# Four input buffers and weight blocks begun one by one in the head of a hybrid decoder layer

## The chip, the cores and the metric

The kernel runs on all 8 cores of one Trainium2 chip, the same program on each with its own data. The metric is the device time of the slowest core, in microseconds, as the median of several runs. Profiles come from one execution and show one core, here core 1, the slowest.

## What is computed

One layer of a decoder: the input is RMS-normalised and multiplied by one wide weight matrix; an RWKV-7 branch and an RG-LRU branch work on the columns, gates merge them, an output projection and a residual add follow, then a final RMS norm. The change touches the first two lines of the layer only; the rest is what waits for them.

```python
def mixer_layer(x, sh_prev, s_wkv, conv_buf, h_lru, ...):
    h = rmsnorm(x, norm_g)        # x * rsqrt(mean(x*x) + eps) * g
    z = h @ w_in                  # 2048 -> 10368 columns
    z_sh, z_rg, z_lx, z_lg, z_m = ...
    zs = z_sh + rwkv_mu * (z_prev - z_sh)
    r, k, v, zw, za = ...         # zw, za: 64 columns each (low rank)
    w = -softplus(-(w_decay0 + tanh(zw) @ w_decay_up)) - 0.5
    a = sigmoid(w_iclr0 + za @ w_iclr_up)
    y, s_wkv_new = wkv7_scan(...)
    ...
    out = x + merged @ w_out
```

Each sequence of 2048 tokens is shared by two cores. A core first runs over the 1024 tokens ahead of its own (`xprev`), for the states only, and then over its own 1024 (`xown`), with outputs. 16 single-token rows of running sequences ride along.

## The kernel before

The tokens are worked on in four stretches p of 512: p = 0 and 1 are the first pass (`xprev`), p = 2 and 3 the second (`xown`). A stretch has four input tiles of 128 tokens x 2048 (1 MB each in float32). Eight head pairs per stretch make 32 units; the units of a pass alternate between its two stretches.

What the head of the program does, step by step (a step is a tuple such as `("x", 0, 3)`, and each engine has its own part of it):

- `("x", p, t)`: SyncE loads tile t of stretch p (line 791); ScalarE squares it with a running sum (1203), takes the reciprocal root by logarithm and exponential (1206, 1209) and writes the scaled bfloat16 copy (1211) into `xn`, which has room for the four tiles of one stretch. Each finished tile counts the semaphore `xn` up.
- `("xt", p, k)`, k = 0 to 15: TensorE transposes 128 columns of all four tiles into one psum bank (line 900, four matmuls); VectorE multiplies by the norm's gain and writes it to the transposed input `hTA` (1501). Three banks of psum take turns.
- `("z24", p)`: TensorE multiplies with the weight block of the low-rank columns (926, 16 matmuls), ScalarE scales (1229), VectorE adds the shifted column (1540, 1542, 1548), and `("zl", p)` takes tanh of one half and copies the other (1234, 1235).
- `("z", p, hp, g, q)`: a quarter (four matmuls, line 937) of weight block g (0 for r, 1 for k, 2 for v) of head pair hp. `("sh", ...)` is the eviction with the token shift, on the same ScalarE and VectorE lines as z24.
- `lora` (960, 1246), `kk`, `kks` (TensorE 874: sum over a head; VectorE 1557), `kkr` (1257, 1259), `av`, `km`, `cl`, `ex` and `b2` (1593 to 1598) prepare a unit's scaled operands. `am` (979), `y1` (984), `lx` (1024) and `ly` (1037) then begin the triangular solve in blocks of 64 tokens. `("st", i)` transposes the 16 running rows' states (916).

The order of the work is made by a planner, a list scheduler in the program: `worklist` gives each step's part on each engine a duration and what it comes after, and `planned` lets the engines take the ready step whose place is earliest. Places are numbers, the unit's index plus an offset. The result is one order per engine, written out as the program; the times in it are guesses of the planner.

Two tile buffers, `XT0` and `XT1`, serve the first pass. SyncE issues the load of a tile when the tile two before it has been scaled. The second stretch's tiles can be scaled only when the first stretch's 16 transposes are done, since they share `xn`. The weights come through GpSimd's queue into six block buffers `WB` (`NW = 6`; 1 MB is read, 0.5 MB of bfloat16 written): four blocks first, then the two low-rank matrices (`lora_w`), the gate tables (`GXW`, `GAW`), masks, and two more blocks; each further block waits until its buffer has been read for the last time. Three loads of state rows (`STIN`) follow tile 3 on SyncE's queue. Nearly everything lies in one big array, `ARENA`, at offsets given out by `carve`, where buffers of different stages may share a place.

Of the kernel before, what the change touches and what calls it, by code (L numbers as in the profile page):

```python
# [175 lines left out]
def worklist():  # L176
# [6 lines left out]
    for p in range(4):  # L183
        for t in range(5 if p == 3 else 4):
            st = ("x", p, t)
            back = ("x", p, t - 2) if t >= 2 or p in (0, 2) else ("x", p - 1, t + 2)
            if p >= 2:
                back = ("x", p, t - 1) if t else ("x", p - 1, 3)
            op(st, "S", 5, (back, "A"))
            op(st, "A", 4.5, (st, "S"), (("xt", p, 15) if t == 4 else ("xt", p - 1, 15), "P"))  # L190
        for k in range(16):
            st = ("xt", p, k)
            op(st, "P", 0.35, (("x", p, 3), "A"), banks=[("p", 1, 1, [(st, "D")])])
            op(st, "D", 0.5, (st, "P"))
# [14 lines left out]
    for n in range(32):  # L209
# [40 lines left out]
        if full:  # L250
# [5 lines left out]
        op(of("b2"), "D", 2.1 if full else 1.4, (of("ex"), "A"), (of("km"), "D"), (of("rt", back=2), "D"), (of("tk", 1, back=2), "P"),  # L256
           (of("tk", 0, back=2), "P"), (of("am", 0, 1, back=2), "P"), (of("am", 0, 0, back=2), "P"))
# [77 lines left out]
def planned():  # L335
# [5 lines left out]
    rows += [(z0 + i / 32, st) for i, st in enumerate(xstage(1) + [("z24", 1), ("zl", 1)] + [("st", i) for i in range(5)])]  # L341
# [26 lines left out]
    while any(waiting.values()):  # L368
        front = min(q[0].place for kinds in waiting.values() for q in kinds.values())
# [61 lines left out]
def build():  # L431
# [132 lines left out]

    ARP = [blocks(2048, NCH, 128) for _ in range(2)]
# [12 lines left out]
    STIN = [ARENA[0:NS, states + o:states + o + w] for o, w in ((0, SHW), (SHW, 3072), (SHW + 3072, 1024))]  # L578
# [10 lines left out]
    FG = hflat[:, 3 * D:4 * D]  # L589

# [69 lines left out]
    def program_pool():  # L660
# [24 lines left out]
        for k in range(4):  # L685
            load(k)
# [18 lines left out]
        for k in range(4, NW):  # L705
            load(k)
# [30 lines left out]
    xload, used = {}, [0, 0]  # L737
    for st in plan.steps:
        if st[0] == "x":
            b = st[2] % 2 if st[1] < 2 else 0  # L740
# [33 lines left out]
    def program_sp():  # L774
        sp.dma_start(out=pvec[:], in_=pvec_d[:, :]).then_inc(s("ld_pvec"), 16)
        sp.dma_start(out=flag[:], in_=flag_d[:, :]).then_inc(s("ld_flag"), 16)
        for st in plan.steps:
            k = st[0]
            p = st[1] if len(st) > 1 else 0
            if k == "x":  # L780
                t = st[2]
                b, c = xload[st]
                if p < 2:
                    if c:
                        sp.wait_ge(s("xn"), num("x", p, t) - 1)
                elif num("x", p, t) == 8:
                    sp.wait_ge(s("xn"), 7)
                else:
                    sp.wait_ge(s("xn"), num("x", p, t))
                if t < 4:  # L790
                    sp.dma_start(out=(XT0, XT1)[b], in_=xrows[p][t * 128:(t + 1) * 128, :]).then_inc(s("ld_x%d" % b), 16)
                else:
                    sp.dma_start(out=XT0[0:NS, :], in_=xs_d[:, :]).then_inc(s("ld_x0"), 16)
                if p == 0 and t == 3:
# [63 lines left out]
    def program_pe():  # L858
# [23 lines left out]
        for st in plan.order["P"]:  # L882
# [10 lines left out]
            elif k == "xt":  # L893
# [5 lines left out]
                for t in range(4):  # L899
                    i = pe.transpose(pv_[:, t * 128:(t + 1) * 128], xn[:, t, kk * 128:(kk + 1) * 128], ident_b[:])  # L900
# [1014 lines left out]
```

## Time and profile before

| | |
|---|---|
| Median of 3 runs | 2116.09 us (2110.34 to 2117.74) |
| The profiled execution | 2116.85 us |
| Its span on core 1 | 2115.5 us (other cores 2096.9 to 2110.9) |
| TensorE, matmul busy | 1745.7 us, 83% |
| VectorE busy | 1210.4 us, 57% |
| ScalarE busy | 1059.7 us, 50% |
| GpSimd busy | 168.9 us, 8% |
| DMA: SyncE's queue, GpSimd's queue | 7.0% and 21.1% of 16 engines' span |
| Mean granted TensorE clock, core 1 | 0.923 |

The span is what lies between the first and the last instruction of the core. Busy shares are means over stages that differ; the stretch in question here is the first twentieth. A timeline row gives start, duration, engine, line, operation, what it writes and reads, how many instructions were merged into it, and in brackets how long the engine had been idle and what released it. The granted clock is 1.00 for 2.4 GHz and 0.50 for 1.2 GHz.

### The profile page before, as it was taken

How to read it: one execution, taken by the hardware profiler on the slowest of the kernel's cores; microseconds unless marked ns; L12 is line 12 of the kernel's file. 1: busy time of each engine (PE TensorE's matmuls, PEld its weight loads, DVE VectorE, ACT ScalarE, POOL GpSimd, SP SyncE). 2: the span in 40 equal slices, each digit the busy share in tenths (PEclk: the TensorE clock that was granted, in tenths of full speed). 3: DMA queues.
4: the chain of work that ended last, by engine and by line, in shares of the span. 5: the costliest groups of instructions: out<-in, count | busy, mean ns of one | idle time of the engine just before them, and what ended most of it. 6: DMA issues, size and time to landing. Idle time of an engine off the chain costs nothing.

```text
span 2115.5 us, 60812 instructions; the slowest of 8 cores (2096.9 to 2115.5 us)
## 1 busy us (share of the span) xinstructions
PE 1745.7 (83%) x22959; PEld 937.3 (44%) x22959; DVE 1210.4 (57%) x2516; ACT 1059.7 (50%) x1978; POOL 168.9 (8%) x213
## 2 busy tenths in 40 slices
PE   2686778788788888888787888888776999999998
PEld 1353445445444544444444444444432444444443
DVE  2365776577667668767676858586753212212243
ACT  3677667866675665555556565565452011111122
POOL 1000000000000001011010102020102111100000
PEclk9797999899899999999999999999787999999999
DMA  9213110311021120403122122213023565644343
GB/s 199 70 32 101 32 20 15 94 33 18 17 44 30 22 42 12 72 12 60 24 42 42 32 42 42 42 16 68 12 41 60 99 102 95 100 85 72 96 148 114
DMA packets 65860, 121.49 MB, mean 57 GB/s; under 512 B 39973, under 2 KB 40206, under 8 KB 62302
## 3 DMA queue, kind: packets, MB, share of 16 engines
q0 software_dynamic: 24512, 72.91, 21.1%
q1 hardware_dynamic: 41070, 44.70, 7.0%
q8 instruction: 196, 3.21, 0.6%
q14 instruction: 82, 0.67, 0.1%
HBM read 177.10 MB, written 13.47 MB: 90 GB/s over the span
## 4 chain that ended last, share of the span: by engine, by line
PE 50%; DVE 17%; ACT 16%; issue 14%; DMA 3%; DVEq 1%; ACTq 0%; POOL 0%; SPq 0%; POOLq 0%
PE pb L937 14%; PE pb L1140 11%; PE pb L1173 6%; PE pb L1151 5%; ACT L1397 2%; PE pb L1018 2%; DMA s_ARENA<-xprev 2%; PE pb L874 1%; DVE s_ARENA L1746 1%; PE pb L867 1%; PE pb L998 1%; DVE s_ARENA L1774 1%; ACT s_ARENA L1203 1%; PE pb L1037 1%; DVE s_ARENA L1636 1%
## 5 line engine op out<-in xcount | busy, mean ns | idle before, releaser
L937 PE MATMUL pb<-s_hTB,s_WB 128*128 128x512 bf16 x1536 | 411.5, 400 | 1.1 <-issue 0.9
L1140 PE MATMUL pb<-s_hTB,s_WB 128*128 128x512 bf16 x1024 | 227.5, 380 | 5.7 <-DVEq L1487 5.7
L937 PE MATMUL pb<-s_HA,s_WB 128*128 128x512 bf16 x768 | 210.3, 405 | 2.1 <-DVE s_shc L1542 1.9
L1802 DVE TENSOR_TENSOR s_ARENA<-pb,s_ARENA 128x512 f32<-128x512 f32 (+1 forms) x96 | 48.3, 517 | 274.7 <-PE pb L1151 274.7
L1424 ACT ACTIVATE s_ARENA<-pb 128x512 f32<-128x512 f32 (+1 forms) x96 | 40.6, 458 | 304.1 <-PE pb L1140 304.1
L937 PEld LDWEIGHTS pb<-s_hTB,s_WB 128*128 128x128 bf16 x1536 | 128.9, 101 | 138.5 <-issue 22.6
L1636 DVE CAST s_ARENA<-pb 128x512 bf16<-128x512 f32 x160 | 109.8, 686 | 122.3 <-PE pb L1037 121.6
L673 POOL DMA_DIRECT2D s_WB<-w_in x106 | 56.7, 536 | 1425.3 <-PE pb L867 796.7
L1140 PEld LDWEIGHTS pb<-s_hTB,s_WB 128*128 128x128 bf16 x1024 | 99.1, 98 | 120.6 <-issue 7.7
L1299 ACT CAST s_ARENA<-pb 128x512 bf16<-128x512 f32 x192 | 110.1, 583 | 76.9 <-PE pb L1019 76.4
L1018 PE MATMUL pb<-s_ARENA 64*64 64x128 bf16 x1536 | 107.7, 235 | 43.2 <-ACT s_ARENA L1299 13.8
L1018 PEld LDWEIGHTS pb<-s_ARENA 64*64 64x64 bf16 x1536 | 83.6, 116 | 102.7 <-issue 100.6
L1037 PE MATMUL pb<-s_ARENA 64*64 64x64 bf16 x2560 | 75.6, 201 | 59.6 <-ACT s_ARENA L1299 34.5
L1329 ACT ACTIVATE s_ARENA<-s_Hf,s_DLt 128x64 f32<-128x64 f32 x224 | 78.4, 350 | 79.6 <-DVE s_Hf L1660 78.9
L1660 DVE SCALAR_TENSOR_TENSOR s_Hf<-pb,s_DLt,s_ARENA 128x64 f32<-128x64 f32 x256 | 71.3, 279 | 78.0 <-PE pb L1091 50.2
L1151 PE MATMUL pb<-s_HA,s_ARENA 128*128 128x512 bf16 x512 | 115.6, 379 | 0.0
L1037 PEld LDWEIGHTS pb<-s_ARENA 64*64 64x64 bf16 x2560 | 60.3, 115 | 99.4 <-issue 98.3
L1019 PE MATMUL pb<-s_ARENA,s_ident_b 64*64 64x64 bf16 x1536 | 101.0, 202 | 2.3 <-issue 2.3
L1302 ACT CAST s_ARENA<-pb 128x512 bf16<-128x512 f32 x96 | 55.8, 581 | 85.6 <-PE pb L1024 43.9
L725 POOL TENSOR_TENSOR s_ARENA<-s_I,s_SMP 128x1024 bf16<-128x1024 bf16 x40 | 80.5, 2012 | 221.4 <-PE pb L1109 221.3
L937 PEld LDWEIGHTS pb<-s_HA,s_WB 128*128 128x128 bf16 x768 | 64.8, 101 | 69.3 <-issue 15.0
L1173 PE MATMUL pb<-s_ARENA 128*128 128x512 bf16 (+1 forms) x396 | 91.3, 379 | 1.7 <-DVE s_ARENA L1807 1.7
(253 smaller groups left out, 3525.4 us busy)
## 6 DMA issues: line engine op xcount, KB each, us to landing
s_WB<-w_in POOLq DMA_DIRECT2D x106, 512.0 KB, 5.1
s_ARENA<-xprev SPq DMA_DIRECT2D x8, 1024.0 KB, 11.3
s_ARENA<-xown SPq DMA_DIRECT2D x8, 1024.0 KB, 5.3
s_hTB<-xown SPq DMA_DIRECT2D x8, 1024.0 KB, 5.3
yp<-s_hTB SPq DMA_DIRECT2D x16, 512.0 KB, 3.4
s_ARENA<-wout POOLq DMA_DIRECT2D x11, 512.0 KB, 6.0
s_ARENA<-swkv SPq DMA_DIRECT2D x8, 512.0 KB, 4.4
o_wkvs<-s_ARENA SPq DMA_DIRECT2D x8, 512.0 KB, 7.2
```

The source lines that it names most:

```text
L725: pool.tensor_tensor(out=DG.rearrange("p (s k) -> p s k", k=64), in0=I2[:].unsqueeze(1).broadcast_to([128, NS, 64]), in1=SMP2[:, hp % 3, ( ...
L937: i = pe.matmul(ps(key)[:, 0:PT], lhsT=wt[:, kc, :], rhs=HT[p // 2][:, kc, cols(p)], start=(kc == 0), stop=(kc == 15))
L1018: pe.matmul(o, lhsT=y[r, ch, :], rhs=xin[r, :, ch, :], start=True, stop=False)
L1019: i = pe.matmul(o[:, 1, :], lhsT=ident_b[r, r], rhs=xin[r, 1, ch, :], start=False, stop=True)
L1037: i = pe.matmul(ps(st)[r, ch * 64:(ch + 1) * 64], lhsT=xin[r, 0, ch, :], rhs=y[r, ch, :], start=True, stop=True)
L1140: i = pe.matmul(ps(st, h)[:, 0:PT], lhsT=wt[:, kc, :], rhs=hTB[:, kc, cols(h)], start=(kc == 0), stop=(kc == 15))
L1151: i = pe.matmul(ps(st, h)[:, 0:PT], lhsT=wt[:, kc, :], rhs=src[:, kc, cols(h)], start=(kc == 0), stop=(kc == 7))
L1173: i = pe.matmul(ps(st, cg)[0:m, 0:512], lhsT=MT[:, j, t * 128:t * 128 + m], rhs=w[:, cg * 512:(cg + 1) * 512], start=(j == 0), stop=(j == 15))
L1299: act.copy(out=o[:, :, g * 4:(g + 1) * 4, :], in_=ps(st)[:].rearrange("p (w a m) -> p w a m", w=2, m=64)).then_inc(empty(st), 1)
L1329: act.activation(out=HD[(ch + 1) % 2][:], in_=Hf[:, hp, :], func=AF.Identity, scale=DLtP[n % 3][:, ch + 1:ch + 2]).then_inc(s("hd"), 1)
L1636: dve.tensor_copy(out=YL[(st[3] + 1) % 2], in_=ps(st)[:].rearrange("p (a m) -> p a m", m=64)).then_inc(empty(st), 1)
L1660: dve.scalar_tensor_tensor(out=Hf[:, hp, :], in0=x, scalar=DLtP[n % 3][:, ch:ch + 1], in1=HD[ch % 2][:], op0=ALU.mult, op1=ALU.add).then_i ...
```

## The change

The diff has four parts, all in the head.

- **Tile buffers.** `XT2` and `XT3` are added, in parts of `ARENA` that the first units need later (`early` is the place of `ARP`, `KTP` and `BTP`; `states` that of `TOKP` and what follows). Each tile t of the first pass has its own buffer, and SyncE waits for the tile four before it. The state rows move to the memory of `hTB` and are loaded behind the second stretch's last tile.
- **A second normalised copy**, `xn1`, for stretch 1. ScalarE's wait for stretch 0's transposes falls away for it. Before unit 0 writes its operands (`b2`) VectorE now waits for all eight scaled tiles and for stretch 1's last transpose.
- **The scaling** of the first pass's tiles is done by VectorE (`tensor_scalar` with the per-token factor `rstd`) and no longer by ScalarE. The second pass keeps ScalarE.
- **The weight blocks.** Two are begun at once. Blocks 2 to 5 follow the small loads, each when the tile before it in number has landed: `wait_ge(ld_x1, 16)`, `(ld_x2, 16)`, `(ld_x3, 16)`, `(ld_x0, 32)`; the last is the second stretch's first tile.

The planner's durations and places change with that: stretch 1's tiles get places right behind stretch 0's (-8.9 in place of about -2), and tile steps no longer hold back the place up to which the engines may run ahead.

```diff
@@ worklist
+            if p < 2:
+                op(st, "S", 4.5, (("x", p - 1, t), "D"))
+                op(st, "A", 2.9, (st, "S"))
+                op(st, "D", 2.2, (st, "A"))
+                continue
...
+           *([(("xt", 1, 15), "P"), (("x", 1, 3), "D")] if n == 0 else []),
@@ planned
-    rows += [(z0 + i / 32, st) for i, st in enumerate(xstage(1) + [("z24", 1), ("zl", 1)] + [("st", i) for i in range(5)])]
+    rows += [(-8.9 + t / 32, ("x", 1, t)) for t in range(4)]
+    rows += [(z0 + i / 32, st) for i, st in enumerate(xstage(1)[4:] + [("z24", 1), ("zl", 1)] + [("st", i) for i in range(5)])]
@@ build
+    XT2, XT3 = [ARENA[:, o:o + D] for o in (states + 2 * D, early)]
+    xn1 = ARENA[:, states:states + 2 * D].bitcast(BF16).rearrange("p (t d) -> p t d", t=4)
...
+    STIN = [hflat[0:NS, o:o + w] for o, w in ((0, SHW), (SHW, 3072), (SHW + 3072, 1024))]
@@ program_pool
-        for k in range(4):
+        for k in range(2):
             load(k)
...
-        for k in range(4, NW):
+        for k in range(2, NW):
+            pool.wait_ge(s("ld_x%d" % ((k - 1) % 4)), 16 * ((k - 1) // 4 + 1))
             load(k)
@@ program_sp
                 if p < 2:
                     if c:
-                        sp.wait_ge(s("xn"), num("x", p, t) - 1)
-                elif num("x", p, t) == 8:
-                    sp.wait_ge(s("xn"), 7)
+                        sp.wait_ge(s("xn"), num("x", p, t) - 3)
...
-                if p == 0 and t == 3:
+                if p == 1 and t == 3:
@@ program_act
-                elif p:
+                elif p >= 2:
                     act.wait_ge(*filled(("xt", p - 1, 15)))
...
-                act.wait_ge(s("xr"), xi + 1)
-                act.activation(out=dst[0:m, :], in_=src[0:m, :], func=AF.Identity,
-                               scale=rstd[0:m, c:c + 1]).then_inc(s("xn"), 1)
+                if p >= 2:
+                    act.wait_ge(s("xr"), xi + 1)
+                    act.activation(out=dst[0:m, :], in_=src[0:m, :], func=AF.Identity,
+                                   scale=rstd[0:m, c:c + 1]).then_inc(s("xn"), 1)
@@ program_dve
+            elif k == "x" and p < 2:
+                t, xi = st[2], num(*st)
+                dve.wait_ge(s("xr"), xi + 1)
+                dve.tensor_scalar(out=(xn, xn1)[p][:, t, :], in0=(XT0, XT1, XT2, XT3)[t], scalar1=rstd[:, xi:xi + 1],
+                                  scalar2=None, op0=ALU.mult).then_inc(s("xn"), 1)
...
+                if n == 0:
+                    dve.wait_ge(s("xn"), 8)
+                    dve.wait_ge(*filled(("xt", 1, 15)))
```

How the planner's result moves is seen on two engines. First TensorE, from its first instruction on. Before, stretch 0's 64 transposes, z24, two whole weight blocks, the low-rank product, and then stretch 1's transposes:

```order
L900 MATMUL pb<-s_ident_b,s_ARENA 128x128 x64
L926 MATMUL pb<-s_HA,s_WB 128x512 x16
L937 MATMUL pb<-s_HA,s_WB 128x512 x32
L960 MATMUL pb<-s_LW,s_lora_w 128x512 x2
L900 MATMUL pb<-s_ident_b,s_ARENA 128x128 x44
L874 MATMUL pb<-s_ARENA,s_onesblk 128x512
L900 MATMUL pb<-s_ident_b,s_ARENA 128x128 x20
L926 MATMUL pb<-s_HA,s_WB 128x512 x16
L916 MATMUL pb<-s_ident_f,s_ARENA 128x16 x57
L979 MATMUL pb<-s_ARENA 64x64 x16
L937 MATMUL pb<-s_HA,s_WB 128x512 x4
L984 MATMUL pb<-s_ARENA 64x64 x16
```

Now (909 is the transposes' line, 935 that of z24, 946 of the weight quarters, 969 of the low-rank product, 882 of the head sum, 925 of the state rows, 988 and 993 of the first masked products):

```order
L909 MATMUL pb<-s_ident_b,s_ARENA 128x128 x64
L935 MATMUL pb<-s_HA,s_WB 128x512 x16
L909 MATMUL pb<-s_ident_b,s_ARENA 128x128 x4
L946 MATMUL pb<-s_HA,s_WB 128x512 x4
...
L969 MATMUL pb<-s_LW,s_lora_w 128x512 x2
L909 MATMUL pb<-s_ident_b,s_ARENA 128x128 x8
L882 MATMUL pb<-s_ARENA,s_onesblk 128x512
L935 MATMUL pb<-s_HA,s_WB 128x512 x16
L925 MATMUL pb<-s_ident_f,s_hTB 128x16 x57
L946 MATMUL pb<-s_HA,s_WB 128x512 x12
L988 MATMUL pb<-s_ARENA 64x64 x16
L993 MATMUL pb<-s_ARENA 64x64 x16
```

The transposes of stretch 1 have moved ahead of the two weight blocks and alternate with their quarters (the left-out rows are the other seven quarters and their transposes), and three quarters of the next block stand ahead of the first masked product.

Then VectorE, from its first work on tiles. Before, 16 evictions of transposes in one piece, z24's shift, those of two weight blocks, and stretch 1's evictions with the scan (1586) and the head sum's (1557) between them:

```order
L1501 TENSOR_SCALAR s_HA<-pb,s_pvec 128x512 x16
L1540 SCALAR_TENSOR_TENSOR s_ARENA<-pb,s_pvec,s_ARENA 128x511
L1542 COPY s_shc<-pb 128x1
L1548 SCALAR_TENSOR_TENSOR s_ARENA<-s_shc,s_pvec,s_ARENA 128x1
...
L1501 TENSOR_SCALAR s_HA<-pb,s_pvec 128x512 x11
L1586 SCALAR_TENSOR_TENSOR s_ARENA<-s_segmask,s_ARENA 128x512
L1557 TENSOR_SCALAR s_ARENA<-pb 128x512
L1501 TENSOR_SCALAR s_HA<-pb,s_pvec 128x512 x5
```

Now (1514 is the scaling of a tile, 1521 the eviction of a transpose, 1560 the shift's first row):

```order
L1514 TENSOR_SCALAR s_ARENA<-s_ARENA,s_rstd 128x2048 x4
L1521 TENSOR_SCALAR s_HA<-pb,s_pvec 128x512 x4
L1514 TENSOR_SCALAR s_ARENA<-s_ARENA,s_rstd 128x2048
L1521 TENSOR_SCALAR s_HA<-pb,s_pvec 128x512 x4
L1514 TENSOR_SCALAR s_ARENA<-s_ARENA,s_rstd 128x2048
L1521 TENSOR_SCALAR s_HA<-pb,s_pvec 128x512 x5
L1514 TENSOR_SCALAR s_ARENA<-s_ARENA,s_rstd 128x2048
L1521 TENSOR_SCALAR s_HA<-pb,s_pvec 128x512 x3
L1514 TENSOR_SCALAR s_ARENA<-s_ARENA,s_rstd 128x2048
L1560 SCALAR_TENSOR_TENSOR s_ARENA<-pb,s_pvec,s_ARENA 128x511
```

The scalings of stretch 1's four tiles stand between the evictions of stretch 0's transposes, behind 4, 8, 13 and 16 of them.

## Rows read from the trace of the kernel before

**Rows 1.** Page: the span in 40 slices of 53 us, busy tenths.

```profile
PE   2686778788788888888787888888776999999998
...
DMA  9213110311021120403122122213023565644343
```

**Rows 2.** Timeline, 0 to 60 us: start, duration, engine, line, operation.

```profile
10.05 1.91 ACT L1203 ACTIVATE s_ARENA<-s_ARENA 128x2048 bf16<-128x2048 f32 x1 [4.85 <-DMA s_ARENA<-xprev]
...
12.53 0.20 ACT L1209 ACTIVATE s_rstd<-s_tq 128x1 f32<-128x1 f32 x1
...
16.90 1.91 ACT L1203 ACTIVATE s_ARENA<-s_ARENA 128x2048 bf16<-128x2048 f32 x1 [2.07 <-DMA s_ARENA<-xprev]
...
33.55 1.91 ACT L1203 ACTIVATE s_ARENA<-s_ARENA 128x2048 bf16<-128x2048 f32 x1 [2.82 <-DMA s_ARENA<-xprev]
...
38.58 4.99 PE L900 MATMUL pb<-s_ident_b,s_ARENA 128*128 128x128 bf16 x44 [38.58 <-ACT s_ARENA L1211]
39.27 3.56 DVE L1501 TENSOR_SCALAR s_HA<-pb,s_pvec 128x512 bf16<-128x512 bf16 x8 [33.07 <-PE pb L900]
...
46.90 3.61 PE L926 MATMUL pb<-s_HA,s_WB 128*128 128x512 bf16 x16 [1.00 <-DVE s_HA L1501]
...
52.37 7.07 PE L937 MATMUL pb<-s_HA,s_WB 128*128 128x512 bf16 x32 [1.86 <-DVE s_shc L1542]
```

**Rows 3.** Timeline, 55 to 180 us, columns as above.

```profile
76.07 2.00 ACT L1211 ACTIVATE s_ARENA<-s_ARENA,s_rstd 128x2048 bf16<-128x2048 f32 x1
...
78.32 4.75 PE L900 MATMUL pb<-s_ident_b,s_ARENA 128*128 128x128 bf16 x44 [18.55 <-ACT s_ARENA L1211]
...
82.91 1.10 PE L874 MATMUL pb<-s_ARENA,s_onesblk 128*128 128x512 f32 x2
...
83.84 0.83 PE L900 MATMUL pb<-s_ident_b,s_ARENA 128*128 128x128 bf16 x12
...
91.77 0.69 DVE L1598 TENSOR_TENSOR s_ARENA<-s_ARENA 128x512 bf16<-128x512 f32 x1
...
92.97 4.52 PE L916 MATMUL pb<-s_ident_f,s_ARENA 16*128 16x16 f32 x57
...
94.96 1.28 ACT L1234 ACT_TABLE_LOAD   x1 [1.14 <-DVE s_ARENA L1548]
...
96.89 0.61 ACT L1235 CAST s_LW<-s_ARENA 64x512 bf16<-64x512 f32 x1
...
97.42 0.64 PE L979 MATMUL pb<-s_ARENA 64*64 64x64 bf16 x16
...
97.99 1.89 PE L937 MATMUL pb<-s_HA,s_WB 128*128 128x512 bf16 x4
...
102.57 1.04 PE L937 MATMUL pb<-s_HA,s_WB 128*128 128x512 bf16 x4
...
105.74 0.44 PE L1037 MATMUL pb<-s_ARENA 64*64 64x64 bf16 x16
```

**Rows 4.** DMA queues, 20 to 25 us: packets, MB, share of 16 engines.

```profile
q1 hardware_dynamic: 111, 0.88, 53.4%
q0 software_dynamic: 108, 0.38, 48.2%
```

**Rows 5.** DMA queues, 32.5 to 37.5 us.

```profile
q0 software_dynamic: 1867, 0.33, 142.1%
q1 hardware_dynamic: 85, 0.34, 48.3%
```

**Rows 6.** DMA queue of SyncE, 5 to 7.5 us.

```profile
q1 hardware_dynamic: 96, 0.79, 95.7%
```

**Rows 7.** VectorE by shape, whole span: count, busy us and mean ns, idle before.

```profile
L1741 DVE TENSOR_SCALAR s_ARENA<-s_ARENA,s_pvec 128x512 f32<-128x512 f32 x32 | 17.3, 541 | 0.1
...
L1752 DVE TENSOR_SCALAR s_ARENA<-s_ARENA,s_pvec 128x16 f32<-128x16 f32 x8 | 2.3, 288 | 0.0
```

**Rows 8.** TensorE by stretch: length, busy us, granted clock, DMA share, GB/s.

```profile
98.00:100.00 2.00, 2.00 (x15) 0.50 0.01 0
```

More of the change, by code:

```diff
@@ L185, in worklist @@
             st = ("x", p, t)
[L186 to L189, printed above, removed]
+            if p < 2:
[3 more added lines that the diff above has]
+                continue
+            back = ("x", p, t - 1) if t else ("x", p - 1, 3)
+            op(st, "S", 5, (back, "D" if p == 2 and t == 0 else "A"))
             op(st, "A", 4.5, (st, "S"), (("xt", p, 15) if t == 4 else ("xt", p - 1, 15), "P"))
@@ L192, in worklist @@
             st = ("xt", p, k)
-            op(st, "P", 0.35, (("x", p, 3), "A"), banks=[("p", 1, 1, [(st, "D")])])
-            op(st, "D", 0.5, (st, "P"))
+            op(st, "P", 0.35, (("x", p, 3), "A" if p >= 2 else "D"), banks=[("p", 1, 1, [(st, "D")])])
+            op(st, "D", 0.5, (st, "P"), *([(("st", i), "D") for i in range(5)] if p == 2 and k == 0 else []))
         if p == 3:
@@ L368, in planned @@
     while any(waiting.values()):
-        front = min(q[0].place for kinds in waiting.values() for q in kinds.values())
+        front = min([q[0].place for kinds in waiting.values() for k, q in kinds.items() if k != "x"])
         idle = True
@@ L563, in build @@
     XCB = carve(NCOL * 2, BF16)
+    early = at[0]
     ARP = [blocks(2048, NCH, 128) for _ in range(2)]
@@ L734, in program_pool @@
                 load_branches(st[1] + 2)
[L737 removed]
+    xload, used = {}, [0] * 4
     for st in plan.steps:
         if st[0] == "x":
[L740 removed]
+            b = st[2] if st[1] < 2 else 0
             xload[st] = (b, used[b])
@@ L790, in program_sp @@
                 if t < 4:
-                    sp.dma_start(out=(XT0, XT1)[b], in_=xrows[p][t * 128:(t + 1) * 128, :]).then_inc(s("ld_x%d" % b), 16)
+                    sp.dma_start(out=(XT0, XT1, XT2, XT3)[b], in_=xrows[p][t * 128:(t + 1) * 128, :]).then_inc(s("ld_x%d" % b), 16)
                 else:
                     sp.dma_start(out=XT0[0:NS, :], in_=xs_d[:, :]).then_inc(s("ld_x0"), 16)
-                if p == 0 and t == 3:
+                if p == 1 and t == 3:
                     sp.dma_start(out=STIN[0], in_=sshift_d[:, :]).then_inc(s("ld_st0"), 16)
@@ L899, in program_pe @@
                 for t in range(4):
-                    i = pe.transpose(pv_[:, t * 128:(t + 1) * 128], xn[:, t, kk * 128:(kk + 1) * 128], ident_b[:])
+                    x = xn1 if p == 1 else xn
+                    i = pe.transpose(pv_[:, t * 128:(t + 1) * 128], x[:, t, kk * 128:(kk + 1) * 128], ident_b[:])
                 i.then_inc(fill(st), 1)
@@ L1220, in program_act @@
                         act.wait_ge(s("smp"), st[2])
+                if k == "z24" and p:
+                    act.wait_ge(s("lwt"), p)
                 if k == "z24" and p >= 2:
@@ L1498, in program_dve @@
                                     in_=ps(st)[:, 0:m * NS].rearrange("p (a s) -> p a s", s=NS)).then_inc(empty(st), 1)
+            elif k == "x" and p < 2:
[3 more added lines that the diff above has]
+                                  scalar2=None, op0=ALU.mult).then_inc(s("xn"), 1)
             elif k == "xt":
                 dve.wait_ge(*filled(st))
+                if p == 2 and st[2] == 0:
+                    for i in range(5):
+                        dve.wait_ge(*emptied(("st", i)))
                 dve.tensor_scalar(out=HT[p // 2][:, st[2], cols(p)], in0=ps(st)[:].bitcast(BF16)[:, 0:PT],
```

5 lines of the change are left out of this document (2 added, 3 removed).

## Prediction, made before the changed kernel was run

> **What bounds the kernel now.** I read the slices of the whole span first. TensorE is busy 7 to 9 tenths nearly everywhere, but only 2 in the first slice (0 to 53 us), where the DMA engines stand at 9 [rows 1]. The diff and the instruction order touch only this head: up to the fifth transform of the first head pair (TensorE, line 1037, which starts at 105.74 us [rows 3]) the rows differ, behind it each engine has the same rows in the same order, apart from five waits that are long over. So the question is how much earlier that one instruction starts; what lies behind it should move along.
>
> The timeline of the head comes second [rows 2, 3]. Four 1 MB input tiles must land, be normalised by ScalarE and be transposed before TensorE begins. Tiles 0 and 1 are there at 10.05 and 16.90 us; tile 3 at 33.55, because with two buffers its load is issued only when tile 1 is normalised. TensorE starts at 38.58, does 16 groups of transposes, the block of line 926 and two weight blocks (32 matmuls, 7.07 us), and then stands idle for 18.55 us until the second half's four tiles are normalised at 78.32 [rows 2, 3]. Those four sit behind the wait for the first half's transposes (one shared copy) and behind each other: ScalarE spends 1.91 us on the squares and 2.00 us on the scaling of each.
>
> The DMA queues come third. With both queues full, SyncE's queue (input) moves 0.88 MB in 5 us and GpSimd's (weights) 0.38 MB, and their time adds up to 101.6% of the engines [rows 4]. That is 0.176 MB/us, 6.0 us for a tile of 1.05 MB. With its own queue alone the input runs at 0.79 MB in 2.5 us, 3.3 us a tile [rows 6]. So the head of the kernel before is limited by three things in turn: buffers, DMA engines, ScalarE.
>
> **Four buffers and single weight blocks.** The input queue is now never empty: tiles 0 to 3 are issued at once, tile 4 as soon as tile 0 is scaled (about 15 us, when tile 2 is still on its way). Does the gating of the weights take their competition away? Two blocks and the small tables still go out first, and blocks 2 to 5 are let go by tiles 1, 2, 3 and 4, one per tile. A weight block at 0.076 MB/us needs 6.9 us of shared time, a tile 6.0, so GpSimd's queue is nearly always occupied. I therefore keep the shared rate. Tile 1 still lands at 16.9. Tile 3 follows two tiles later: 16.9 + 12.0 = 28.9. All eight: 16.9 + 6 x 6.0 = 52.9. On top comes the burst of small packets (2048 of the gate tables): in the 5 us around it the input moved 0.34 MB instead of 0.88 [rows 5], so 0.54 MB or 3.1 us are lost once. The last tile lands at 56.0, the last but one at 50.0. Bounds for a tile: 3.3 us (alone) and 9.1 (6.0 + 3.1, every tile disturbed). I take 6.0, because that window has the same two queues, both full.
>
> **Scaling on VectorE.** Eight operations of 128x2048 from SBUF replace eight of ScalarE at 2.00 us. No such operation is in the trace. The nearest: 541 ns for 512 elements, 288 ns for 16, same engine, type and form [rows 7], so 0.51 ns an element and 541 + 1536 x 0.51 = 1.32 us; as the upper bound four times 541 ns, 2.16 us. I take 1.32, since the two rows give the slope. ScalarE's chain for a tile becomes squares to reciprocal root, 10.05 to 12.73, 2.7 us [rows 2]. A landed tile is ready 2.7 + 0.3 (hops) + 1.3 = 4.3 us later, 4.8 before. Only the first half's last tile and the second half's last lie on the path; the other six scalings hide in the DMA time.
>
> **TensorE's first part.** It starts at 28.9 + 4.3 + 0.3 = 33.5 instead of 38.58. That gain does not last: VectorE's order now puts the scaling of each second-half tile between the first half's transposes (behind 4, 8, 13 and 16 of them), and three psum banks let TensorE run only three ahead. So the last three evictions stand behind tile 6 (the last but one): 50.0 + 4.3 = 54.3, three evictions at 0.45 us [rows 2] bring 55.6, and the first block runs from 55.9, later than the 46.90 of before. It takes 3.61 us at full clock [rows 2], 6.6 at half clock by the ratio 1.89 to 1.04 of the four-matmul rows [rows 3]. The second half can start when tile 7 is scaled and TensorE is free: 56.0 + 4.6 = 60.6 against 59.5 to 62.5. I take T = 61.0, where before it was 78.32.
>
> **From T to the transform.** Now transposes and the two weight blocks are interleaved, so what stood on both sides of the idle stretch comes together. TensorE: 64 transposes at 0.83/12 = 0.069 us make 4.4, 32 matmuls 7.1, the small product 0.4 and about 0.4 for switching: the head sum (1.10 us) starts at T + 12.3 [rows 2, 3]. In the kernel before it took from 82.91 to 92.46, 9.55 us, through ScalarE and VectorE to the end of the last scaled operand [rows 3]. The new order puts the low-rank block's work into this chain: its copy and blend, about 1.8 us, tanh and copy with a table load (94.96 to about 97.5, 2.55), a second table load to get back (1.28), hops 0.6: 6.2 us. Chain: T + 12.3 + 9.55 + 6.2 = T + 28.1. Beside it TensorE has the second block (3.6), the state transposes (4.52) and three quarters of a weight block (3.1 to 5.7): T + 25.2 to T + 27.8, so the chain decides. From the first masked product to line 1037 it took 97.42 to 105.74, 8.3 us, with five quarters in between [rows 3]; two are left, and I put 5.3 us, which the alternation of engines keeps. Line 1037 starts at T + 33.4 = 94.4 instead of 105.74: **11.3 us earlier**.
>
> **Edits at no cost.** The wait on GpSimd has only weight loads behind it; block 2, the most urgent, lands by about 42 us and is needed at T + 6 = 67. The state rows are loaded after tile 7, land by about 60 and are needed at T + 17 = 78; without that cover each us late costs one. The added waits of VectorE on line 1593 (before's) and on the second pass's first transpose name work that precedes them in its chain by 10 us or more. The second pass's first load goes out at about 60 instead of 73.
>
> **Sum.** The profiled execution took 2116.85 us, 0.8 over the median of 2116.09. 2116.85 - 11.3 = 2105.6; against the median 2104.8. Forecast 2105.
>
> **Rivals.** (a) The weights hardly compete. If half of the six tiles behind tile 1 run alone, they take 3 x 3.3 + 3 x 6.0 = 27.9 instead of 36, T is 53 and the time 2097. For it: one block at a time, and a block alone would be quick. Against: by rows 4 a block outlasts a tile.
> (b) TensorE is cold through the merged stretch. Behind the state transposes the trace has granted clock 0.50 (1.2 GHz) at 98 to 100 us [rows 8], after matmuls of 16 columns, and four matmuls take 1.89 us instead of 1.04. From 33 to 55 us TensorE now works in short bursts between tiles. If the eight quarters run at half clock they cost 8 x 0.85 = 6.8 us more: 2111 to 2112. Against: merged work is dense. The Trainium skill (TensorE: Matmul & The Clock Gate, section "HAM oscillation — how this bites in real kernels") speaks against this change here: short bursts between DMA waits let the clock fall each time, and it advises to keep the work of a stage together; by it the forecast would be this rival.
> (c) Slower. VectorE stands in order behind tiles that have not landed, and everything of the first half waits with it. If every tile takes 9.1 us as in the disturbed window, the last lands at 28.9 + 36.4 = 65.3, T is 70 and 2 us of gain remain; from about 9.4 us a tile nothing is left, at 10.5 the time is 2120. Against: the small packets come once.
> (d) The gain is real in the head and is lost later, for instance to the clock's phase: about 2114 to 2118. Against: the order behind line 1037 is unchanged and nothing there waits for an absolute time.
>
> **Chances.** Forecast 0.52, (a) 0.15, (b) 0.19, (c) 0.05, (d) 0.09. A measurement of this kernel tells about 0.3% (6.3 us) from no change, so faster means below 2109.8, slower above 2122.4. Faster: 0.49 of the forecast, all of (a), 0.09 of (b) = 0.73. Slower: 0.04 of (c). Same: 0.23. Range: the forecast with T between 57 and 64 gives 2101 to 2108, with (a) and (b) 2097 to 2112; (c), (d) and the tails stay out.
>
> **What would show it.** Right: tile 3's squares start near 29, TensorE's first transposes near 33.5, its first block near 56, the second half's transposes near 61 with no idle stretch of more than 6 us behind them, line 1037's successor near 94, and the scalings at 1.3 us. Wrong: tiles 4 to 7 at less than 5 or more than 7 us distance; half clock behind T; a wait of TensorE for weights; or a shift at that transform that the end of the span doesn't show.

## The result, and the profile after

| | before | after |
|---|---|---|
| Median of four runs of each | 2114.38 us (2110.34 to 2117.74) | 2098.11 us (2095.45 to 2139.82) |
| Ratio, 95% interval | | 0.9917 [0.9895, 0.9939], 17.5 us less |
| Profiled execution, its span | 2116.85, 2115.5 us (core 1) | 2099.12, 2098.1 us (core 6) |
| TensorE, matmul busy | 1745.7 us (22959 records) | 1701.7 us (22654 records; the matmuls are the same, so the fall is at least in part missing records) |
| Fifth transform of the first head pair, mean of 8 cores | 103.5 us | 84.4 us |

The forecast was 2105 with a range of 2097 to 2112. The time fell by half as much again as the forecast said, to the lower edge of the range, the place of rival (a). (The highest run after is a disturbed one and stands outside the ratio; the other three and a fifth, 2094.91, which go into it, have the mean 2096.6.)

The page of the kernel after, slices of 52 us, PE and DMA, answers to [rows 1]:

```profile
PE   2886887687788877887787878777766999999998
...
DMA  9322111111112022204031221212023555544343
```

The second slice has gone from 6 to 8 tenths; in the slices behind it little has moved.

The timeline of the kernel after, core 6, 0 to 62 us, answers to [rows 2] and the first of [rows 3]. L1212 is the squares of a tile, L1514 the scaling, L909 the transposes, L935 the low-rank block (z24), L946 the weight quarters:

```profile
12.65 1.28 DVE L1514 TENSOR_SCALAR s_ARENA<-s_ARENA,s_rstd 128x2048 bf16<-128x2048 f32 x1 [5.73 <-ACT s_rstd L1218]
...
23.75 1.91 ACT L1212 ACTIVATE s_ARENA<-s_ARENA 128x2048 bf16<-128x2048 f32 x1 [4.08 <-DMA s_ARENA<-xprev]
...
28.07 1.91 ACT L1212 ACTIVATE s_ARENA<-s_ARENA 128x2048 bf16<-128x2048 f32 x1 [1.63 <-DMA s_ARENA<-xprev]
...
32.25 1.91 ACT L1212 ACTIVATE s_ARENA<-s_ARENA 128x2048 bf16<-128x2048 f32 x1 [1.50 <-DMA s_ARENA<-xprev]
32.39 3.24 PE L909 MATMUL pb<-s_ident_b,s_ARENA 128*128 128x128 bf16 x28 [32.39 <-DVE s_ARENA L1514]
...
42.13 1.91 ACT L1212 ACTIVATE s_ARENA<-s_ARENA 128x2048 bf16<-128x2048 f32 x1 [2.05 <-DMA s_ARENA<-xprev]
...
48.41 6.09 PE L935 MATMUL pb<-s_HA,s_WB 128*128 128x512 bf16 x15 [4.06 <-DVE s_HA L1521]
48.72 1.91 ACT L1212 ACTIVATE s_ARENA<-s_ARENA 128x2048 bf16<-128x2048 f32 x1 [3.61 <-DMA s_ARENA<-xprev]
...
51.51 1.29 DVE L1514 TENSOR_SCALAR s_ARENA<-s_ARENA,s_rstd 128x2048 bf16<-128x2048 f32 x1 [3.83 <-ACT s_rstd L1218]
...
54.34 0.39 PE L909 MATMUL pb<-s_ident_b,s_ARENA 128*128 128x128 bf16 x4
...
56.36 1.02 PE L946 MATMUL pb<-s_HA,s_WB 128*128 128x512 bf16 x4 [1.63 <-DVE s_shc L1562]
```

The squares of tile 2 start at 23.75, then every 4 to 5 us, tile 6 at 42.13, the last tile at 48.72: forecast were 6.0 us a tile and 56.0. The second half starts at 54.34 (forecast 61.0). The same view, 70 to 90 us, answers to the last of [rows 3]:

```profile
82.43 0.44 PE L988 MATMUL pb<-s_ARENA 64*64 64x64 bf16 x16
...
85.99 0.44 PE L1046 MATMUL pb<-s_ARENA 64*64 64x64 bf16 x16
```

The transform starts at 85.99, in the kernel before at 105.74.

The two DMA queues of the kernel after, 28 to 36 us (packets, MB, share of the 16 engines), against [rows 4]:

```profile
DMA packets 994, 2.52 MB, mean 315 GB/s; under 512 B 696, under 2 KB 696, under 8 KB 696
...
q1 hardware_dynamic: 340, 2.44, 85.6%
q0 software_dynamic: 654, 0.08, 15.9%
```

The input moves 2.44 MB in 8 us, 0.305 MB/us, where the forecast took 0.176. That is close to its rate alone, 0.79 MB in 2.5 us or 0.316 [rows 6]. GpSimd's queue is not empty: 654 packets of the gate tables, but only 0.08 MB, and no packet of 4 KB (weights) at all, since the counts under 512 B and under 8 KB are the same.

### The profile page after: what moved, and what is told of

It reads as the page before. It is cut to its first block, busy times and chain, and to the rows that moved or that the text cites. A ratio compares the mean times of both kernels' runs of the same rounds, so it can differ in the third digit from the quotient of the medians.

```text
span 2098.1 us, 60514 instructions; the slowest of 8 cores (2084.8 to 2098.1 us)
## 1 busy us (share of the span) xinstructions
PE 1701.7 (81%) x22654; PEld 936.6 (45%) x22959; DVE 1223.2 (58%) x2524; ACT 1043.2 (50%) x1969; POOL 166.9 (8%) x213
## 4 chain that ended last, share of the span: by engine, by line
PE 49%; DVE 18%; issue 15%; ACT 15%; DMA 3%; DVEq 1%; ACTq 0%; POOL 0%; SPq 0%; another core or an unknown queue 0%; POOLq 0%
PE pb L946 14%; PE pb L1149 11%; PE pb L1182 6%; PE pb L1160 5%; DMA s_ARENA<-xprev 2%; ACT L1409 2%; DVE s_ARENA L1769 1%; PE pb L875 1%; DVE s_ARENA L1797 1%; PE pb L882 1%; PE pb L1027 1%; PE pb L1046 1%; DVE s_ARENA L1659 1%; PE pb L1007 1%; ACT s_ARENA L1311 1%
## 5 line engine op out<-in xcount | busy, mean ns | idle before, releaser
L946 PE MATMUL pb<-s_hTB,s_WB 128*128 128x512 bf16 x1400 | 388.5, 406 | 24.9 <-issue 19.2
L1149 PE MATMUL pb<-s_hTB,s_WB 128*128 128x512 bf16 x994 | 225.6, 380 | 7.3 <-DVEq L1499 5.7
L946 PE MATMUL pb<-s_HA,s_WB 128*128 128x512 bf16 x676 | 185.7, 399 | 17.8 <-issue 13.5
L946 PEld LDWEIGHTS pb<-s_hTB,s_WB 128*128 128x128 bf16 x1536 | 130.5, 101 | 142.8 <-issue 30.4
L1436 ACT ACTIVATE s_ARENA<-pb 128x512 f32<-128x512 f32 (+1 forms) x96 | 40.6, 457 | 304.1 <-PE pb L1149 297.7
L1027 PE MATMUL pb<-s_ARENA 64*64 64x128 bf16 x1536 | 107.6, 236 | 41.9 <-DVE s_ARENA L1659 12.3
L946 PEld LDWEIGHTS pb<-s_HA,s_WB 128*128 128x128 bf16 x768 | 64.2, 101 | 66.3 <-issue 13.3
```

What stands on the lines that cost most here:

```text
L946: i = pe.matmul(ps(key)[:, 0:PT], lhsT=wt[:, kc, :], rhs=HT[p // 2][:, kc, cols(p)], start=(kc == 0), stop=(kc == 15))
L1027: pe.matmul(o, lhsT=y[r, ch, :], rhs=xin[r, :, ch, :], start=True, stop=False)
L1149: i = pe.matmul(ps(st, h)[:, 0:PT], lhsT=wt[:, kc, :], rhs=hTB[:, kc, cols(h)], start=(kc == 0), stop=(kc == 15))
```

## Experiments

All marks below are means over the eight cores of one profiled execution; "last tile" is the start of its squares (before, and in e8 and e10, ScalarE itself was late for it), "first block" that of z24 on TensorE, "transform" the instruction that stood on line 1037 before. The gain at the end is (1 - ratio) x 2114 us, with an interval of 3 to 6 us to either side.

| kernel | last tile | first block | transform | gain there | ratio | gain at the end |
|---|---|---|---|---|---|---|
| before | 72.7 | 46.5 | 103.5 | | | |
| after | 47.4 | 45.7 | 84.4 | 19.0 | 0.9917 | 17.5 |
| e1 weights as before | 50.2 | 49.0 | 87.5 | 16.0 | 0.9946 | 11.4 |
| e2 no waits | 45.8 | 45.2 | 84.2 | 19.3 | 0.9916 | 17.8 |
| e3 tables last | 51.4 | 50.4 | 88.8 | 14.7 | (2 runs) | 15 |
| e4 ScalarE scales | 48.5 | 40.6 | 87.1 | 16.4 | 0.9943 | 12.0 |
| e5 two buffers | 63.8 | 63.4 | 101.5 | 2.0 | 1.0001 | -0.2 |
| e6 scalings late | 47.2 | 40.2 | 79.9 | 23.6 | 0.9887 | 23.9 |
| e7 and one copy | 46.5 | 39.8 | 79.6 | 23.9 | 0.9896 | 22.0 |
| e8 first half first | 56.9 | 41.9 | 91.4 | 12.1 | 0.9938 | 13.1 |
| e9 one block ahead | 45.3 | 37.1 | 81.2 | 22.3 | 0.9879 | 25.6 |
| e10 buffers alone | 52.0 | 41.6 | 91.0 | 12.5 | 0.9961 | 8.2 |

What is gained at the transform arrives at the end within 5 us in every kernel, so rival (d) is out. The intervals at the end of e1, e2, e4 and e6 to e9 overlap with that of the kernel after, so what these change in it is shown at the transform alone.

**The theory** after the result (A): what the input gets depends on what stands at the head of GpSimd's queue. Weight packets take half of the engines' time, the 2048 packets of the gate tables only a sixth, and the weights queued behind them wait. In the new order only two weight blocks are ahead of the tables, so from about 26 us on the input runs nearly alone. (The last section has the packet counts for it.) The rival: the gating of the blocks by the tiles keeps the weights away.

**e1: the weights as before**, four blocks ahead and no waits.

```diff
-        for k in range(2):
+        for k in range(4):
             load(k)
...
-        for k in range(2, NW):
-            pool.wait_ge(s("ld_x%d" % ((k - 1) % 4)), 16 * ((k - 1) // 4 + 1))
+        for k in range(4, NW):
             load(k)
```

> The changed kernel with the weight blocks begun as in the kernel before: four, then the small tables, then two, without waits on tiles. Marks are means over the eight cores: the last tile's squares start at 47.4 us in the changed kernel, the first product on the line of ly (1046) at 84.4 (before: 103.5). Theory A (the 2048 small packets of the gate tables stand in GpSimd's queue ahead of blocks 2 to 5 and take turns with input packets one for one, but each is short, so the input goes at nearly its own rate while they last): here the two queues share until about 35 us, tiles 2 to 4 land at 22, 28 and 34 instead of 22.9, 27.5 and 31.4, the last one at 49 to 50, ly at 86 to 87, the time 2 us longer. Rival B (the waits on tiles keep the weights away): the shared rate of 6.0 us a tile throughout, last tile at 53 to 56, ly at 91 to 94, 7 us longer. Rival C (four outstanding loads take a larger share by themselves): last tile 47 to 48, ly within 1 us of 84.4.

Tile 3 comes 1.1 us later, tile 4 already 3.6, the last 2.8 (50.2), the transform at 87.5: nearest to theory A (49 to 50, 86 to 87) and outside the marks of both rivals. The ratio is 0.9946 [0.9926, 0.9966].

**e2: the four waits alone taken out.**

```diff
         for k in range(2, NW):
-            pool.wait_ge(s("ld_x%d" % ((k - 1) % 4)), 16 * ((k - 1) // 4 + 1))
             load(k)
```

> The changed kernel without the four waits of GpSimd on tiles; the order of its loads stays (two blocks, small tables, four blocks). Theory A: blocks 2 to 5 cannot move before the tables in the same queue, about 43 us, and their waits were over by 33 us; so nothing changes: last tile 47 to 48 us, ly within 1 us of 84.4, time within 2 us. Rival B (the waits do it): last tile at 53 to 56, ly at 91 to 94. Rival C: nothing changes either.

Nothing changes: 84.2 against 84.4, ratio 0.9916 [0.9896, 0.9935]. Begun one by one or at once, the blocks lie behind the tables. The gating of the blocks by the tiles is not what helps.

**e3: the gate tables behind the last of the six blocks**, the waits kept.

```diff
-            pool.dma_start(out=GXW[o, :, :], ...)
-            pool.dma_start(out=GAW[o, :, :], ...)
...
         for k in range(2, NW):
...
             load(k)
+            pool.dma_start(out=GXW[o, :, :], ...)
+            pool.dma_start(out=GAW[o, :, :], ...)
```

> The changed kernel with the four loads of the gate tables moved behind block 5 on GpSimd's queue; the waits on tiles stay. Theory A: blocks 2 to 5 now share the DMA engines from about 21 us on, a tile takes about 6 us, the last lands at 52 to 54, ly starts at 89 to 91 us, the time is 5 us longer. Rival B (the waits keep the weights away) and rival C (four outstanding loads take a larger share): the last tile stays at 47 to 49 us or comes earlier, since the small packets are gone from the head, and ly at 82 to 85.

The DMA queues of this kernel, 28 to 36 us, the same columns:

```profile
q1 hardware_dynamic: 178, 1.33, 51.6%
q0 software_dynamic: 185, 0.69, 51.0%
```

Without the tables in between, the input gets 0.166 MB/us, and the tiles behind tile 4 are 6 to 7 us apart: the forecast's rate, to 6%. The last tile comes at 51.4, the transform at 88.8. This is the sharpest pair: the same bytes, the same waits, only the order in one queue, and the input's share is 85.6% or 51.6%. Of the time there are two runs, 2097.73 and 2097.94 us, without an interval, so what the order is worth at the end of the span, beside the 4.4 us at the transform, is not shown.

**e4: the scaling on ScalarE again**, in the new order (the diff below leaves out VectorE's part).

```diff
-                if p >= 2:
-                    act.wait_ge(s("xr"), xi + 1)
...
+                act.wait_ge(s("xr"), xi + 1)
+                act.activation(out=dst[0:m, :], in_=src[0:m, :], func=AF.Identity,
+                               scale=rstd[0:m, c:c + 1]).then_inc(s("xn"), 1)
```

> The changed kernel with the first pass's tiles scaled by ScalarE again (own copy, four buffers and weights as changed, same order). My theory: the scaling on VectorE is worth 0.7 us on the last tile (2.00 against 1.28 us), and costs the first half that its last evictions stand behind tile 6; without it the first block (mark z24, 45.7 us) starts at about 40 us, but what follows waits for the last tile all the same: ly at 83 to 85.5 us, time within 2 us. Rival: a good part of the gain comes from VectorE taking over the scaling, ly at 87 us or later, time 3 us or more longer.

The first block runs 5 us earlier, because nothing stands between VectorE's evictions any more, and yet the transform comes 2.7 us later. TensorE, core 3, timeline:

```profile
41.44 3.61 PE L935 MATMUL pb<-s_HA,s_WB 128*128 128x512 bf16 x16 [1.00 <-DVE s_HA L1518]
57.60 0.59 PE L909 MATMUL pb<-s_ident_b,s_ARENA 128*128 128x128 bf16 x4 [12.55 <-ACT s_ARENA L1220]
59.00 1.87 PE L946 MATMUL pb<-s_HA,s_WB 128*128 128x512 bf16 x4 [0.81 <-DVE s_shc L1559]
```

and the same core by stretch (length, busy us, granted clock, DMA share, GB/s):

```profile
48.00:60.00 12.00, 1.59 (x7) 0.50 0.86 168
```

Here the first block no longer fills the wait for the last tile. TensorE idles 12.55 us, the granted clock is 0.50 (1.2 GHz), and the first quarter of the merged stretch takes 1.87 us instead of 1.02: rival (b), in this kernel. About 1 us of the 2.7 is the last tile, which came later (48.5 against 47.4); the rest lies behind the idle stretch. The expectation missed that; the mark of its rival, 87 us or later, came true.

**e5: two tile buffers**, all else as after (the waits of the weight blocks name the same tiles).

```diff
-            b = st[2] if st[1] < 2 else 0
+            b = st[2] % 2 if st[1] < 2 else 0
...
-                        sp.wait_ge(s("xn"), num("x", p, t) - 3)
+                        sp.wait_ge(s("xn"), num("x", p, t) - 1)
```

> The changed kernel with two tile buffers again for the first pass; own copy, VectorE scaling, order and weights stay. Marks as before: last tile 47.4 us, ly 84.4 in the changed kernel. My theory: the buffers matter because the load of tile t + 2 now waits until tile t is landed, squared and scaled (about 4.3 us) and an input tile takes 4 to 6 us: tile 2 at about 25 us, tile 3 at 29 to 30, the last one at 50 to 53, ly at 87 to 90 us, time 3 to 5 us longer than the changed kernel. Rival: the own copy and the moved scaling alone carry the gain, since two tiles in flight keep the DMA engines busy enough: last tile at 47 to 49, ly within 1.5 us of 84.4.

The whole gain is gone: 1.0001 [0.9986, 1.0015]. Core 5: the timeline of tile 3, what SyncE's queue waited for (us in total, times, longest), and the load of tile 3 (KB, us from issue to landing) with the packets of 20 to 28 us:

```profile
40.45 1.91 ACT L1212 ACTIVATE s_ARENA<-s_ARENA 128x2048 bf16<-128x2048 f32 x1 [13.91 <-DMA s_ARENA<-xprev]
```

```profile
SPq L795 <- DVE s_ARENA L1514: 52.5, 6, 16.2
```

```profile
q0 software_dynamic: 2163, 0.62, 75.0%
q1 hardware_dynamic: 165, 1.22, 41.9%
...
s_ARENA<-xprev SPq DMA_DIRECT2D x1, 1024.0 KB, 19.6
```

A load goes out only when the tile two before is scaled. That alone does not make tile 3 late; the kernel before has the same rule and gets it at 33.55 [rows 2]. Here its load goes out at about 21 us but takes 19.6 us to land, and from 20 to 28 us 2163 packets, most of them the tables', pass in GpSimd's queue. Tile 3 lands at 40 instead of 28, and VectorE's order parks the first half's transposes behind late tiles, which is rival (c)'s mechanism. So this kernel says that the new order needs the buffers, not that they are worth 17 us by themselves.

**e10: the buffers alone**: four of them, with ScalarE's scaling, one copy and the weights as before (the diffs of e1 and e4, and this; the planner's durations follow).

```diff
+                if p == 1 and t == 0:
+                    act.wait_ge(*filled(("xt", 0, 15)))
...
+                act.activation(out=xn[0:m, t if t < 4 else 0, :], in_=src[0:m, :], func=AF.Identity,
+                               scale=rstd[0:m, c:c + 1]).then_inc(s("xn"), 1)
```

> Four tile buffers alone: the scaling is ScalarE's again, both halves share one normalised copy, so the second half's first scaling waits for the first half's last transposes, and four weight blocks go out first as in the kernel before. Theory A (the buffers are the gain, the rest adds a few us): tiles land as with the weights as before, the last at 50 to 51 us, TensorE's second half starts at 55 to 57, the transform at 87 to 90 instead of 103.5 in the kernel before, time 2100 to 2105. Theory B (buffers need the own copy and VectorE's scaling to pay): ScalarE's 4.5 us a tile behind the first half's transposes (39) puts the second half's last tile at 58 or later, the transform at 93 or later, time 2107 or more.

Between the two: the transform at 91.0, 12.5 us earlier than before, and ratio 0.9961 [0.9941, 0.998]. ScalarE and TensorE, timeline of core 6:

```profile
41.22 2.00 ACT L1221 ACTIVATE s_ARENA<-s_ARENA,s_rstd 128x2048 bf16<-128x2048 f32 x1 [3.56 <-PE pb L908]
...
57.48 0.58 PE L908 MATMUL pb<-s_ident_b,s_ARENA 128*128 128x128 bf16 x4 [11.79 <-ACT s_ARENA L1221]
```

ScalarE works through the second half's tiles at 4.7 us each once the shared copy is free (41.22), later than they land, and TensorE idles 11.79 us and starts cold (58.88, 1.86 us for the four matmuls of a quarter). The buffers give about two thirds of the gain at the transform, and about half at the end (8.2 of 17.5, each to about 4 us); the rest needs the other parts. They are not quite alone: the planner's new places stay in this kernel, and the state rows, 456 KB that stood ahead of tile 4 on SyncE's queue before, stay behind tile 7. What these two are worth no run shows.

**e6: VectorE's scalings of the second half behind the first half's evictions**, by one more condition for the planner.

```diff
-                op(st, "D", 2.2, (st, "A"))
+                op(st, "D", 2.2, (st, "A"), *([(("xt", 0, 15), "D")] if p else []))
```

> The changed kernel with one more rule for the planner: the second half's tiles are scaled behind the first half's last eviction on VectorE, so that no eviction stands behind a tile that has not landed. Theory: the first block (z24) starts at 40 us instead of 45.7, as in the run with ScalarE's scaling; three quarters of the next block run before the second half's transposes; TensorE then waits 5 us or more for the last tile (47.4 us) and its clock falls; ly at 82 to 85 us, time within 2 us of the changed kernel. Rival: the waiting evictions cost their full 5 to 6 us, ly at 78 to 80 us, time 4 us shorter.

Its timeline, core 1:

```profile
40.38 3.61 PE L935 MATMUL pb<-s_HA,s_WB 128*128 128x512 bf16 x16 [1.00 <-DVE s_HA L1521]
```

The first block runs 5.5 us earlier and at full pace (3.61 us for 16, after 6.09 for 15), three quarters of the next block follow, and the transform starts at 79.9. The ratio is 0.9887 [0.986, 0.9913]: the parking of the evictions cost 4.6 us at the transform, as the expectation's rival said. At the end the intervals of the two kernels overlap.

**e7: e6 with one shared copy.**

```diff
-                    x = xn1 if p == 1 else xn
+                    x = xn
...
-                dve.tensor_scalar(out=(xn, xn1)[p][:, t, :], ...)
+                dve.tensor_scalar(out=xn[:, t, :], ...)
```

> As the run with late scaling, but with one normalised copy for both halves again (the second half's tiles are scaled into the first half's place, behind its transposes and evictions, at about 40 us). Theory: tiles 4 to 6 have landed by then and are scaled in 1.3 us each, the last tile lands at 47 us anyway; so ly within 1 us of the run with late scaling, and the own copy is worth nothing once the order is so. Rival: the own copy is needed for the gain: ly 3 us or more later than there.

No difference: transform 79.6, ratio 0.9896 [0.9866, 0.9926]. In e6's order the scaling stands behind the transposes anyway, so the second copy frees nothing.

**e8: the first half's work first**: e6 with three blocks ahead, longer tile durations and later places for the second half's transposes.

```diff
-    rows += [(z0 + i / 32, st) for i, st in enumerate(xstage(1)[4:] ...
+    rows += [(-1.5 + i / 32, st) for i, st in enumerate(xstage(1)[4:] ...
...
-        for k in range(2):
+        for k in range(3):
```

> A version meant to beat the changed kernel: the second half's scalings behind the first half's evictions, the second half's transposes behind both weight blocks, the low-rank product and the head sum of the first unit (places from -1.5 in the plan, 7 us planned for each of its tiles), and three blocks begun at once instead of two, so that block 2 lands near 29 us. Theory: TensorE works through the first half's blocks while the last tiles land (first block at 40 to 41 us, both weight blocks done by about 51), and behind the last tile (48 to 49 us) stand only the second half's transposes, its first block and the state rows; ly at 74 to 78 us, time 6 to 10 us shorter than the changed kernel: 2086 to 2090. Rival: the chain over ScalarE and VectorE behind the last tile decides, ly at 82 us or later, time within 2 us.

Meant as the best, it missed: transform 91.4, ratio 0.9938 [0.9922, 0.9955]. TensorE, core 5:

```profile
62.83 2.04 PE L882 MATMUL pb<-s_ARENA,s_onesblk 128*128 128x512 f32 x2 [7.05 <-ACT s_ARENA L1264]
...
75.82 0.64 PE L988 MATMUL pb<-s_ARENA 64*64 64x64 bf16 x16 [2.31 <-DVE s_ARENA L1621]
...
76.82 5.48 PE L935 MATMUL pb<-s_HA,s_WB 128*128 128x512 bf16 x16
...
92.57 0.63 PE L1046 MATMUL pb<-s_ARENA 64*64 64x64 bf16 x16
```

With the two weight blocks used up early, nothing dense is left to fill the first unit's chain through ScalarE and VectorE: TensorE waits 7.05 us, the head sum takes 2.04 us instead of 1.10 and the second z24 5.48 instead of 3.61. And the second half's block, the state rows and five weight quarters now stand between the first masked product (75.82) and the transform (92.57), 16.8 us where the kernel after has 3.6 (82.43 to 85.99). So the order that e8 undoes is worth more than the head start.

**e9: e6 with one block ahead of the tables**, which tests A once more.

```diff
-        for k in range(2):
+        for k in range(1):
...
-        for k in range(2, NW):
+        for k in range(1, NW):
```

> The kernel with the second half's scalings behind the first half's evictions, and one weight block instead of two ahead of the low-rank matrices and the gate tables. Theory A (while the 2048 gate-table packets stand in GpSimd's queue the input runs at 0.31 to 0.33 MB/us, so the earlier they stand there the sooner the input is through): tile 1 lands at 13.5 to 14.5 us, the following tiles 3.4 to 4.5 us apart, the last at 37 to 41 instead of 47.2; the weights are held until then, so the second block lands at 41 to 43 and the third at 46; the transform of the first head pair's fifth step starts at 73 to 77 instead of 79.9, and the time is 3 to 6 us below that kernel's 2091.9. Theory B (the gain is that one block's bytes less are ahead, whoever stands in the queue): tiles 5 to 6 us apart, the last at 44 to 46, transform at 77 to 79, 1 to 3 us less. Theory C (the weights held back become the wait): TensorE idles for the second block until 47 or later, transform at 80 or later, no gain.

The DMA queues, core 6, 24 to 32 us, and TensorE on core 4:

```profile
q1 hardware_dynamic: 347, 2.53, 87.8%
q0 software_dynamic: 653, 0.08, 15.8%
```

```profile
49.79 4.46 PE L946 MATMUL pb<-s_HA,s_WB 128*128 128x512 bf16 x12 [9.15 <-DMA s_WB<-w_in]
```

As A says, the fast stretch comes earlier: tiles 2 to 6 are 3.6 to 4.7 us apart and the first block starts 3.1 us before e6's. But the last tile lands at 45.3, later than A's 37 to 41, and TensorE then waits 9.15 us for the second block, whose weights stood behind the tables (theory C). The transform is 1.3 us later than in e6, the ratio 0.9879 [0.9858, 0.9901], not to be told from e6. The last tile comes late in the kernel after too. Its two queues, core 6, 40 to 44 us:

```profile
q1 hardware_dynamic: 74, 0.35, 69.0%
q0 software_dynamic: 351, 0.10, 38.7%
```

SyncE's queue moves 0.35 MB here and 0.17 in 44 to 48 us, far under the rate before, while more of the small packets pass (351 packets, against 167 in 28 to 32 us). A load lands in sixteen parts, each with its own record on the load's semaphore: those of the last tile land over 7.0 to 9.6 us in the kernel after (eight cores), over 1.7 to 4.0 in e3, where the tables stand behind. So the slow end goes with the tables; what slows the input's packets there no run separates, since the state rows move in the same time.

## Why the prediction was right or wrong

**The step that failed** is "I therefore keep the shared rate", and with it 6.0 us for each of the six tiles behind tile 1. It was argued from [rows 4], a window in which weight packets fill GpSimd's queue, and it holds where that is so (e3: 0.166 MB/us against 0.176). In the new order it is so only up to about 20 us. Behind that the table packets stand ahead of the weights and hold them back, and the input has 0.305 MB/us, 4 to 5 us a tile. Tile 6 starts at 42.13 on the profiled core, 7.9 us before the forecast's 50.0, the last tile at 48.72, 7.3 us before 56.0.

The other term, 3.1 us for one burst of small packets [rows 5], did not fail in size: beside a full input queue the packets cost almost nothing, but the last tile follows 7.7 us behind the one before it (mean of the cores), the four ahead of it 4.0 to 4.5 us. That this is the burst is likely from e3, not separated.

**Rival (a)** has the right outcome, T = 53 and 2097 against 54.3 and about 2097, and its claim, that the weights hardly compete, holds from about 26 us. Its cause is wrong: it spoke of one block at a time by the gating, and e2 shows that the gating does nothing.

**Right:** the scaling, 1.28 us (1.32 from the slope of two rows). The first transposes at 32.39 (33.5), 1.1 early, of which 0.8 are tile 3's. The parking of the evictions behind tile 6, which puts the first block late (48.41) and at half pace, 6.09 us for 15 recorded matmuls (6.6 for 16); e6 confirms it by undoing it. On this core T waits for that block's end (54.50) and not for the last tile, scaled at 52.80.

**Right by luck in part:** the chain from T to the transform, 31.7 us (33.4). Its terms are off in both directions: T to the head sum 14.1 us (12.3; the head sum starts at 68.43), from there to the first masked product 14.0 (15.75), from there to the transform 3.6 (5.3). The forecast let the chain through ScalarE and VectorE decide; in the trace its last operand (82.15) and TensorE's three quarters (82.50) end nearly together.

**The sum by its own steps:** T came 6.7 us earlier, the chain was 1.7 shorter, so the transform came 8.4 us earlier than 94.4. The gain there is 19.0 us as a mean of the cores instead of 11.3, and 17.5 +- 4.7 us at the end.

**Rival (b)** is out for the kernel after: the quarters of the merged stretch take 1.02 to 1.03 us. The idle stretch that would have made TensorE cold there is filled by the late first block, as e4 and e10 show by leaving it open (1.87 and 1.86 us). The first block itself runs at half pace. The Trainium skill (TensorE: Matmul & The Clock Gate, section "HAM oscillation — how this bites in real kernels") speaks of just that, clock lost in waits between bursts: this trace agrees for the first block, and not for the stretch on which rival (b) put the price.

**Rival (c)** needed 9.4 us a tile; they came at 4 to 7. Its mechanism shows in e5.

**The edits at no cost** cost nothing that shows: the first weight quarter of the second half waits 1.63 us, for VectorE's blend and not for weights. But block 2 did not land by 42 us: its load went out at 17.45 and took 37.2 us behind the tables, to 54.6, and its first quarter runs at 61.19.

## What to carry to other kernels

A rate read where two DMA queues are both full holds only for that mix of packets: before using it, ask what stands at the head of the other queue then, and how large its packets are. When an in-order engine is given work on data that arrives late, look at what is queued behind it: moving the second half's scalings behind the evictions gave another 4.6 us at the transform. An early start of one block was worth nothing where it opened an idle stretch in front of the next dense one (e4); with three quarters of the next block behind it, it paid (e6).

## What the runs showed of the hardware that was not expected

In both windows with weights in GpSimd's queue the packet counts of the two queues are nearly equal, 111 to 108 [rows 4] and 178 to 185 (e3), though the sizes differ by two. Over 28 to 36 us of the kernel after, with 128-byte packets in GpSimd's queue, they are 340 to 654. But that window mixes two stretches; its first half, core 6, 28 to 32 us:

```profile
q1 hardware_dynamic: 167, 1.24, 88.1%
q0 software_dynamic: 167, 0.02, 8.1%
```

The counts are equal here too, and within 2 of each other on each of the eight cores. With equal counts the sizes make the shares: against 4 KB packets the input has half of the time, against 128 bytes 88.1%. The Trainium skill (DMA: Bandwidth & Descriptors, section "Queues, rings and completion order") says that each DMA engine takes turns between its queues packet by packet. All three windows agree with that (the page's packet can hold several descriptors; whether it is the profile's, no run shows). From 32 to 36 us the counts are 173 to 487, and why they part there no run separates.

So small transfers issued early shield a bulk transfer on another queue from the bulk behind them, here for some 15 us. Where only one or two tile loads stood in the input's queue, most of the same packets passed within 5 to 8 us, and the input had 0.07 to 0.15 MB/us ([rows 5] and e5).

Second, the granted clock column doesn't show every slow stretch. TensorE of the kernel after, by stretch, core 6 and then core 0:

```profile
48.00:54.50 6.50, 6.08 (x18) 1.00 1.13 198
```

```profile
38.50:48.00 9.50, 4.64 (x26) 0.50 1.37 164
```

On core 6 it says 1.00, yet 15 of these matmuls took 6.09 us, and 16 of the same line 3.61 in e6. Before them TensorE had done short groups of transposes with waits of 1.6 to 4.1 us in between. The trace of this core holds no clock record before 53.8 us, and the column reads 1.00 where there is none; on core 0, whose records begin at 34.8 us, it shows 0.50 (1.2 GHz) ahead of the same block and into it (the block starts at 45.70 there). So the duration of a known instruction is the safer reading.
